# The head of a two-layer encoder: load order of the first FFN unit and a first shift in two column halves

### What does this kernel compute?

```python
mod = jax.nn.silu(c) @ w_ada + b_ada            # (sequences, 9 * 1024)
sh1, sc1, ga1, sh2, ... = [m[:, None, :] for m in jnp.split(mod, 9, axis=-1)]
h = rms_norm(x, gains[0]) * (1 + sc1) + sh1
x = x + MACARON_W * ga1 * rms_norm(swiglu(h, w_f1_in, w_f1_out), gains[1])
# swiglu: gate, up = jnp.split(h @ w_up, 2, axis=-1); (silu(gate) * up) @ w_down
# w_f1_in is 1024 x 5632, w_f1_out 2816 x 1024
```

### What does the change do?

SyncE requests the first FFN unit ahead of all adaLN weights. The shift's 4 MB are fetched as quarters of 512 rows by 512 columns, the left columns first, and the second FFN unit is requested only when the last of them has landed. The left half of the shift is multiplied, copied, transposed and added by itself, and the tiles 0 to 3 are modulated with it. On TensorE the third quarter is multiplied ahead of the first FFN unit, the fourth behind tile 0 of it, and the right half is transposed behind tile 1. ScalarE copies the right rows behind the modulation of tile 3, and VectorE adds the right half behind the low part of tile 3. The first unit's split moves ahead of the scale's addition.

```diff
--- before.py
+++ after.py
@@ -352,6 +352,9 @@
         ada_rows_ready = sem("ada_rows_ready")
         ada_tr = sem("ada_tr")
         mod_ready = sem("mod_ready")
+        left_rows_ready = sem("left_rows_ready")
+        left_tr = sem("left_tr")
+        left_mod_ready = sem("left_mod_ready")
         params_tr = sig("params_tr", 1, start=1)
         params_ready = sig("params_ready", 1)
         silu_ready = sig("silu_ready", 2 * KF)
@@ -472,6 +475,10 @@
         KA_BANK = (2, 3, 0, 1)
         TM_BANK = (2, 3, 0, 2, 3, 0)
 
+        def half_columns(slot):
+
+            return w_ada_slot[slot][:].rearrange("p a n -> p (a n)").rearrange("p (k n) -> p k n", n=512)
+
         def per_seq(component):
 
             return mod[:, component, :, 1:NSEQ].unsqueeze(3).broadcast_to([P, KD, B, S])
@@ -519,14 +526,19 @@
                                  src.rearrange("(k p) n -> p k n", p=P)
                                  ).then_inc(raw_landed[slot].sem, 16)
 
-            for n, component in ((0, 1), (1, 0)):
-                for q in range(4):
-                    slot = ADA_SLOT[n][q]
-                    sp.dma_start(w_ada_slot[slot][:],
-                                 T["w_ada"][0, q * 256:(q + 1) * 256, component * 1024:(component + 1) * 1024]
-                                 .rearrange("(k p) n -> p k n", p=P)).then_inc(head_ada_landed[slot], 16)
-                if n == 0:
-                    hidden_columns(T["w_ffn1_in"], 0, 0, 0, 0)
+            hidden_columns(T["w_ffn1_in"], 0, 0, 0, 0)
+            for q in range(4):
+                slot = ADA_SLOT[0][q]
+                sp.dma_start(w_ada_slot[slot][:],
+                             T["w_ada"][0, q * 256:(q + 1) * 256, 1024:2048]
+                             .rearrange("(k p) n -> p k n", p=P)).then_inc(head_ada_landed[slot], 16)
+            for q in range(4):
+                half, rows = q // 2, q % 2
+                slot = ADA_SLOT[1][q]
+                sp.dma_start(half_columns(slot),
+                             T["w_ada"][0, rows * 512:(rows + 1) * 512, half * 512:(half + 1) * 512]
+                             .rearrange("(k p) n -> p k n", p=P)).then_inc(head_ada_landed[slot], 16)
+            sp.wait_ge(head_ada_landed[ADA_SLOT[1][3]], 16)
 
             for l in range(DEPTH):
                 def slot_free(u):
@@ -857,10 +869,12 @@
             act.wait_ge(x_landed, 32)
             for k in range(TT):
                 sum_x(k)
-            ada(0)
             act.wait_ge(raw_landed[0].sem, raw_landed[0].at(0, 0) + 32)
             act.activation(first_hi[:], w_raw[0][:], ACT.Copy).then_inc(hi_ready.sem, 1)
-            ada(1)
+            ada(0)
+            act.wait_ge(ada_used, 6)
+            act.wait_ge(ada_tr, 1)
+            act.activation(ada_rows[:, 0:P], ps[:, ADA_BANK, 0:P], ACT.Copy).then_inc(left_rows_ready, 1)
 
             for l in range(DEPTH):
                 def split_hi(u, slot):
@@ -888,9 +902,13 @@
 
                     folded = ((FOLD_HEAD, FOLD_F2)[l], FOLD_F1[l], FOLD_GAP1[l])[nth]
                     act.wait_ge(gain_folded, folded)
-                    if nth == 0 and l == 0:
-                        act.wait_ge(mod_ready, HEAD)
                     for f in range(KD):
+                        if nth == 0 and l == 0 and f == 0:
+                            act.wait_ge(left_mod_ready, 1)
+                        if nth == 0 and l == 0 and f == KD // 2:
+                            act.wait_ge(ada_used, 8)
+                            act.activation(ada_rows[:, P:2 * P], ps[:, ADA_BANK, 0:P], ACT.Copy).then_inc(ada_rows_ready, 1)
+                            act.wait_ge(mod_ready, HEAD)
                         if f % 2 == 0:
                             act.wait_ge(prompt_tr.sem, prompt_tr.at(l, 4 * (nth - 1) + f // 2 + 1))
                         scale, shift = mod[:, 3 * nth + 1, f, 0:1], mod[:, 3 * nth, f, 0:1]
@@ -1239,15 +1257,24 @@
                 dve.tensor_tensor(samples_4d(own_tok[2]), samples_4d(own_tok[2]), per_seq(3 * (nth % 3)), ALU.add)
                 dve.drain()
 
+            dve.wait_ge(hi_ready.sem, hi_ready.at(0, 1))
+            dve.tensor_tensor(first_lo[:], w_raw[0][:], first_hi[:].bitcast(F32), ALU.subtract).then_inc(lo_ready.sem, 1)
             ada(0, 1, P + 8)
             dve.drain()
             fold_gain(1, P + 16).then_inc(gain_folded, 1)
             dve.drain()
+            half_of = lambda a: slice(a * KD // 2, (a + 1) * KD // 2)
             scale_samples(0)
-            dve.wait_ge(hi_ready.sem, hi_ready.at(0, 1))
-            dve.tensor_tensor(first_lo[:], w_raw[0][:], first_hi[:].bitcast(F32), ALU.subtract).then_inc(lo_ready.sem, 1)
-            ada(1, 0, P)
-            dve.drain()
+
+            def add_shift_half(a):
+
+                dve.tensor_tensor(mod[:, 0, half_of(a), :], ps[:, ADA_BANK_B, 0:P].rearrange("p (f s) -> p f s", s=32)[:, :, 0:NSEQ],
+                                  params_t[:, P + 4 * a:P + 4 * a + 4].unsqueeze(2).broadcast_to([P, 4, NSEQ]), ALU.add
+                                  ).then_inc((left_mod_ready, mod_ready)[a], 1)
+                dve.drain()
+
+            dve.wait_ge(left_tr, 1)
+            add_shift_half(0)
 
             for l in range(DEPTH):
                 def split_lo(g, slot):
@@ -1284,7 +1311,6 @@
                     for f in range(KD):
                         split_prompt(nth, f)
 
-                half_of = lambda a: slice(a * KD // 2, (a + 1) * KD // 2)
                 half_tok = lambda a: own_tok[2][:, a * 512:(a + 1) * 512]
 
                 def scale_half(nth, a):
@@ -1319,6 +1345,17 @@
                     if nth == 2:
                         scale_half(nth, 1)
                     split_prompt(nth, 1)
+                    if nth == 0:
+                        split_prompt(nth, 2)
+                        split_prompt(nth, 3)
+                        dve.wait_ge(ada_tr, 2)
+                        add_shift_half(1)
+                        shift_half(nth, 1)
+                        high_half(1)
+                        low_half(1)
+                        for f in range(4, KD):
+                            split_prompt(nth, f)
+                        return
                     shift_half(nth, 1)
                     split_prompt(nth, 2)
                     high_half(1)
@@ -1851,13 +1888,34 @@
                 ada_transpose(n, ADA_BANK)
                 ada_transpose(n + 1, ADA_BANK_B, ada_rows_b)
 
-            for n in range(HEAD):
-                if n > 0:
-                    pe.wait_ge(ada_rows_ready, n)
-                ada_quarters(n, range(4))
-                if n > 0:
-                    pe.wait_ge(mod_ready, n)
-                ada_transpose(n)
+            def shift_rows(q):
+
+                slot = ADA_SLOT[1][q]
+                pe.wait_ge(head_ada_landed[slot], 16)
+                for k in range(4):
+                    for g in range(4):
+                        m = pe.matmul(ps[32 * g:32 * g + 32, ADA_BANK, 0:P], silu_cT[:, q % 2 * 4 + k, :],
+                                      half_columns(slot)[:, k, g * P:(g + 1) * P],
+                                      start=(q % 2 + k == 0), stop=(q % 2 == 1 and k == 3))
+                m.then_inc(ada_used, 1)
+
+            ada_quarters(0, range(4))
+            ada_transpose(0)
+            shift_rows(0)
+            shift_rows(1)
+            pe.wait_ge(left_rows_ready, 1)
+            pe.wait_ge(mod_ready, 1)
+            pe.transpose(ps[:, ADA_BANK_B, 0:P], ada_rows[:, 0:P], ident[:]).then_inc(left_tr, 1)
+            shift_rows(2)
+
+            def right_shift(f):
+
+                if f == 1:
+                    shift_rows(3)
+                if f == 2:
+                    pe.wait_ge(ada_rows_ready, 2)
+                    pe.wait_ge(left_mod_ready, 1)
+                    pe.transpose(ps[:, ADA_BANK_B, 0:P], ada_rows[:, P:2 * P], ident[:]).then_inc(ada_tr, 1)
 
             for l in range(DEPTH):
                 def split_ready(g):
@@ -1870,11 +1928,13 @@
                     pe.matmul(out, w, al, start=False, stop=False)
                     return pe.matmul(out, wl, a, start=False, stop=last)
 
-                def column_tiles(bank, hi, lo, ats, stride, nth, midway=None):
+                def column_tiles(bank, hi, lo, ats, stride, nth, midway=None, between=None):
 
                     for f in range(KD):
                         if f == KD // 2 and midway is not None:
                             midway()
+                        if between is not None:
+                            between(f)
                         pe.wait_ge(act_ready.sem, act_ready.at(l, nth * KD + f + 1))
                         for half, at in enumerate(ats):
                             cols = slice(at + f * stride, at + f * stride + P)
@@ -1882,16 +1942,16 @@
                                                act_hi[:, f, :], act_lo[:, f, :], f == 0, f == KD - 1)
                     return m
 
-                def hidden(u0, h0, norm, j, s, first=False):
```

(12 more changed lines are left out.)

### What did one profiled run look like?

How to read it: one execution, slowest core, us unless ns; L and a number is a source line. 1 busy time by engine, 2 the same in 40 slices (tenths; PEclk the granted TensorE clock), 3 DMA queues, 4 the chain that set the end, 5 groups by cost and what they waited for, 6 DMA issues and landing times.

```text
span 1634.6 us, 25907 instructions
## 1 busy us (share of the span) xinstructions
PE 1589.3 (97%) x10150; PEld 1448.9 (89%) x10150; DVE 813.8 (50%) x1202; ACT 585.3 (36%) x815; POOL 151.5 (9%) x227
## 2 busy tenths in 40 slices
PE   4999999999999999999999999999999999999998
PEld 3999998879998799998879999987899879999987
DVE  3433442467658643443364444326675685444424
ACT  3322222264445522222262222224535644222222
POOL 5000000010242010000010000000105310000000
PEclk8999999999999999999999999999999999999999
DMA  9677744653345567444557744355534273444432
GB/s 350 187 238 233 242 129 154 206 168 104 103 135 168 167 214 236 121 125 153 181 184 231 233 129 128 129 180 180 142 105 129 83 231 104 122 125 120 134 121 86
DMA packets 253127, 266.01 MB, mean 163 GB/s; under 512 B 11728, under 2 KB 216654, under 8 KB 253043
## 3 DMA queue, kind: packets, MB, share of 16 engines
q1 hardware_dynamic: 230944, 183.52, 37.3%
q0 software_dynamic: 22080, 81.26, 14.5%
q10 hardware_dynamic: 18, 0.04, 0.0%
HBM read 258.70 MB, written 6.09 MB: 162 GB/s over the span
## 4 chain that ended last, share of the span: by engine, by line
PE 90%; DVE 5%; ACT 2%; DVEq 1%; SPq 1%; DMA 1%; issue 1%; ACTq 0%
PE ps L1869 20%; PE ps L1871 19%; PE ps L1870 19%; PE ps L1914 7%; PE ps L1916 7%; PE ps L1918 7%; PE ps L1832 2%; DMA w_ada_g<-in_w_ada_dram 1%; PE ps L1950 1%; PE ps L1948 1%; PE ps L1949 1%; DVE x L1343 1%; PE ps L1931 1%; SPq L517 1%; PE ps L2204 0%
## 5 line engine op out<-in xcount | busy, mean ns | idle before, releaser
L1869 PE MATMUL ps<-act_hi,w_hi 128*128 128x384 f32 x1696 | 572.6, 338 | 0.0
L1871 PE MATMUL ps<-act_hi,w_lo 128*128 128x384 f32 x1696 | 567.1, 334 | 0.0
L1870 PE MATMUL ps<-act_lo,w_hi 128*128 128x384 f32 x1696 | 566.8, 334 | 0.0
L1256 DVE TENSOR_TENSOR w_lo<-w_raw,w_hi 128x2048 fp32r<-128x2048 f32 x158 | 363.7, 2302 | 237.7 <-ACT w_hi L885 206.3
L1869 PEld LDWEIGHTS ps<-act_hi,w_hi 128*128 128x128 f32 x1696 | 318.4, 188 | 10.3 <-issue 9.9
L885 ACT ACTIVATE w_hi<-w_raw 128x2048 fp32r<-128x2048 f32 x128 | 245.3, 1917 | 226.9 <-PE ps L1918 226.9
L1870 PEld LDWEIGHTS ps<-act_lo,w_hi 128*128 128x128 f32 x1696 | 318.5, 188 | 0.0
L1871 PEld LDWEIGHTS ps<-act_hi,w_lo 128*128 128x128 f32 x1696 | 318.3, 188 | 0.0
L945 ACT ACTIVATE silu_g<-ps 128x384 f32<-128x384 f32 x88 | 43.3, 492 | 551.2 <-PE ps L1871 551.2
L1386 DVE TENSOR_TENSOR hid_f<-silu_g,ps 128x384 f32<-128x384 f32 x88 | 48.8, 554 | 377.7 <-ACT silu_g L945 377.7
L1914 PE MATMUL ps<-w_hi,hid_hi 128*128 128x512 f32 x480 | 148.6, 391 | 0.0
(11 more groups left out here) (412 smaller groups left out, 1535.7 us busy)
## 6 DMA issues: line engine op xcount, KB each, us to landing
w_raw<-in_w_ffn_in_dram SPq DMA_DIRECT2D x176, 512.0 KB, 5.1
w_ada_sb<-in_w_ada_dram POOLq DMA_DIRECT2D x45, 1024.0 KB, 7.1
w_raw<-in_w_ffn_out_dram SPq DMA_DIRECT2D x88, 512.0 KB, 4.1
w_raw<-in_w_in_dram SPq DMA_DIRECT2D x46, 512.0 KB, 4.6
w_ada_g<-in_w_ada_dram POOLq DMA_DIRECT2D x16, 1024.0 KB, 5.5
w_raw<-in_w_out_dram SPq DMA_DIRECT2D x16, 512.0 KB, 4.7
w_ada_g<-in_w_ada_dram SPq DMA_DIRECT2D x5, 1024.0 KB, 11.9
w_ada_s<-in_w_ada_dram POOLq DMA_DIRECT2D x3, 1024.0 KB, 9.7
```

The source lines that it names most:

```text
L1256: dve.tensor_tensor(w_lo[slot][:], w_raw[slot][:], w_hi[slot][:].bitcast(F32), ALU.subtract).then_inc(lo_ready.sem, 1)
L1869: pe.matmul(out, w, a, start=first, stop=False)
L1870: pe.matmul(out, w, al, start=False, stop=False)
L1871: return pe.matmul(out, wl, a, start=False, stop=last)
```

### How long did it take before?

| what | value |
|---|---|
| measured time, median | 1635.41 us |
| the profiled execution's own time | 1636.23 us |
| its span in the trace | 1634.6 us |
| TensorE busy | 1589.3 us (97%) |
| VectorE / ScalarE / GpSimd busy | 50% / 36% / 9% |
| granted TensorE clock, 20 to 30 us | 0.96 |
| granted TensorE clock, 30 to 40 us | 0.50 |
| granted TensorE clock, 40 to 50 us | 0.85 |
| granted TensorE clock, 50 to 130 us | 1.00 |
| TensorE busy, 20 to 30 / 30 to 40 us | 5.32 / 5.72 us |
| TensorE busy in each 10 us from 40 to 130 us | 10.00 us |

### What was predicted before the run?

Up to the first FFN product, loads were taken to bind; afterwards TensorE is 97% busy. Starting the second unit near 46.1 us instead of 49.94 us saves 3.8 us, giving 1631.6 us, range 1629.8 to 1634.2 us.

### Faster or slower?

The edit hardly moved the run time (-0.3%).

The changed kernel takes 1630.45 us (median of 9 runs, 1629.31 to 1633.21), the kernel before 1635.61 us on the same chips (9 runs, 1632.43 to 1637.26). The ratio is 0.997, with a 95% interval of 0.9962 to 0.9979, so 3.4 to 6.2 us are saved. The profiled execution has a span of 1628.8 us, 5.8 us shorter than the one before.

A forecast was written before the change was run, and what follows sets the result against it.

The forecast's parts named there:

- The last adaLN quarter stays where it is: Adaptive-norm loads at the kernel's head: bytes ahead of the last quarter stay the same, so it lands near 32.7 us.
- The first product near 32.4 us: First FFN unit: left columns complete with the shift's second quarter from 27.52 us, so its first product starts 6.4 us earlier.
- Tiles 0 to 4: First FFN unit: tiles 0 and 1 take 1.9 us each, last quarter's product 1 us between; tile 4 ready near 40.4 us.
- The second unit binds: Second FFN unit: landed by about 41 us, split in 2.0 plus 2.3 us, starts near 46.1 us instead of 49.94 us.
- The feared slower side: Deferred second unit shares transfer engines with GpSimd's two adaLN loads, lands near 47 us, products start at 51.5 us: 1637 us.

### Why was the prediction right, and which of its terms were off?

**The main cause.** The first FFN product starts on the left half of the shift, while the last quarter of the adaLN weights is still on its way. In the profile it starts at 32.69 us instead of 38.81 us, and the second unit 4.1 us earlier. With the loads and column halves kept, but the left tiles held back until the right half of the shift was there, the kernel took 1635.04 us, the time of before (ratio 0.9996). With the halves and the early tiles alone, in the old request order, it took 1630.93 us (ratio 0.9967), the whole gain. With the request order alone it took 1636.31 us (ratio 1.0).

**The time.** The prediction was 1631.6 us, with 1629.8 to 1634.2 us as its range and 3.8 us saved. Measured were 1630.45 us and, on another occasion, 1631.69 us, 5.2 and 4.0 us below the kernel before measured beside it. The head saves 4.01 us in one trace of the changed kernel and 2.36 us in another.

**The last adaLN quarter stays where it is.** Right for the request order: with that alone its product started at 32.75 us, as before the change. In the narrower columns the quarter came half a microsecond later: SyncE, which waits for it, requested the second unit at 33.26 us, and with the left tiles held back its product started at 33.21 us.

**The first product near 32.4 us.** It came at 32.69 us: the second quarter was used from 27.90 us, 0.4 us later than before the change, and its product took 1.20 us and not the 1 us assumed. At the low clock it takes more: 1.69 us in another trace of the same kernel, where the first product came at 33.23 us. The forecast left out a second path of the same length: TensorE also multiplies the third quarter before its first product, from 30.61 us for 1.94 us at the low clock, and that ended at 32.55 us, just when tile 0 was ready. Left columns that came still sooner could not have been used while that product stands ahead.

**Tiles 0 to 4.** These terms were mis-sized, and their errors cancelled by luck. Tile 0 was given 1.9 us and took 2.26 us (32.69 to 34.95 us), as its first product at the low clock takes 0.66 us and not 0.32 us. The last quarter's product was given 1 us, the size at the full clock, and took 1.33 us. Tile 1 was given 1.9 us at the low clock; the clock had risen by then and it took 1.1 us. With the first product 0.3 us late, tile 1 ended at 37.4 us, where the same steps of the forecast give 37.2 us, and the right shift was ready at 37.9 us, where 38 us was forecast. From there VectorE shifts and splits four sample tiles and splits the prompt's, and tile 4 started at 40.30 us, where 40.4 us was forecast. The first unit then ended at 44.6 us, as forecast.

**The second unit binds.** Right, but only just: 45.84 us, where 46.1 us was forecast, with TensorE waiting 0.43 us for the low part. This keeps back 0.4 us of the gain. What sets the time is the right half of the shift: ready at 37.9 us, it lets ScalarE modulate the four right tiles and take up the second unit at 41.51 us, where 41.7 us was forecast.

**The feared slower side, a landing near 47 us of the second unit, which is requested only when the last quarter is there.** It did not happen: requested at 33.26 us, the unit was there in time, and ScalarE took it up at 41.51 us with no wait for the load. Without the deferral its products started at 45.94 us, so the wait neither costs nor brings anything of size. The third unit does come later, taken up at 48.20 us instead of 45.29 us, into slack.

**What the sum left out: the clock in each execution.** The profiled execution was 5.8 us shorter, 1.4 us of it between 1342 and 1362 us, where the clock was back after 8 slow products (over 0.5 us) instead of 17. A second trace of the same kernel had 9 there, but 18 instead of 10 near 550 us, a granted clock of 0.66 instead of 1.00 from 1300 to 1310 us, and a second unit at 47.48 us instead of 45.84 us; its span was 1633.4 us, only 1.2 us shorter than before. So the stretches vary within a kernel, by 4.6 us between these two traces, as much as the change is worth. Near 1350 us the four traces with early left tiles and no delay, the second of the changed kernel among them, had 8 or 9 slow products, the three whose first FFN product comes near 38.8 us (the kernel before, the request order alone, the left tiles held back) 17 or 18, and the changed kernel delayed by 37 transposes, which came there as late as these, had none. The time of arrival does not explain that, and whether the shorter stretch belongs to the change stays open. Open too is whether the request order shifts the clock in the head by a few tenths on average: the traces differ by 2.4 to 4.0 us of head saving with the same order, which would hide it.

The Trainium skill, page "TensorE: Matmul & The Clock Gate", Part 1, says that how many products run at the low clock at a kernel's start is "run-variable". The traces agree: 6 and 9 in the head of one kernel.

### What carries over to other kernels?

When the last of several loads holds back a long serial chain (product, copy, transpose, add, modulate), split the result by columns, and not only the load, so that the first half can be consumed while the second comes; splitting the load with the consumer still waiting for all of it gave nothing here. Count the gain at the next unit's start and not at the first product: 6.1 us earlier there became 4.1 us here, because the product of the last quarter, the wait for the right half and the split of the next unit filled in. To attribute a difference of a few microseconds from one trace each, follow it along the run with common marks, and repeat the trace before crediting the change with a stretch that it doesn't touch.

### What did the runs show of the hardware?

- One kernel's two traces differ by 4.6 us in span (1628.8 and 1633.4 us), and the stretches at a granted clock of half speed, 1.2 GHz of 2.4 GHz, differ with it: 6 and 9 products over 0.5 us in the head, 10 and 18 near 550 us, 8 and 9 near 1350 us. Each such product costs 0.15 us, the difference between starts every 0.32 us and every 0.17 us, so these 12 are an estimated 1.8 us. The second trace loses a further 2.7 us near 1305 us, where its granted clock was 0.66 from 1300 to 1310 us and that of the first 1.00, and it regains about 1 us near 503 us, where the clock from 500 to 505 us was 1.00 against 0.68.
- The clock need not fall at all: the delayed kernel came back to its products at 1350.67 us after the same 2.36 us of idle time as the kernel before at 1351.23 us, with a granted clock of 1.00 from 1350 to 1360 us against 0.66. In the second trace of the changed kernel, after 2.37 us of idle time, it was at the higher level for the first eight products and fell only near 1352.7 us.
- A 1 MB quarter costs TensorE the same in either shape, 1.98 us at the low clock for 256 rows by 1024 columns and for 512 rows by 512 columns.
